# Attention: the reciprocal root of each head output's variance moves from ScalarE to GpSimd

## What was changed

The factor 1 / rms is computed on GpSimd instead of ScalarE. Before: a logarithm of var / 128 + eps and an exponential of -0.5 times that, two instructions on 128x4 in ScalarE's queue. After: an addition of 128 eps and a power of -0.5, two instructions on 128x4 in GpSimd's queue; the missing factor sqrt(128) is put into the constant that `keep_turned` multiplies by. The new instructions are issued in one loop with the DMAs of the casts, in the order of the steps: a unit's factor stands one step after its `close`. The places of `close`, `normalize`, `turn` and `keep_turned` stay.

```diff
     own.link(dve.tensor_scalar(out=k.cst[:, CC_SG:CC_SG + 1], in0=k.prm[:, PC_SG:PC_SG + 1],
-                               scalar1=(1.0 - LAMBDA_INIT), scalar2=None, op0=ALU.mult))
+                               scalar1=(1.0 - LAMBDA_INIT) * math.sqrt(P), scalar2=None, op0=ALU.mult))
...
-def pool_casts(k, pool):
-
-    piece = 0
+def cast_pieces(k):
     for src, dst, rows, sem in ((k.w_out_d, k.w_out_b, D, k.d_cast_out), (k.w_gate_d, k.w_gate_b, D, k.d_cast_gate),
                                 (k.w_up_d, k.w_up_b, D, k.d_cast_up), (k.w_down_d, k.w_down_b, D_FF, k.d_cast_down)):
         for r0 in range(0, rows, P):
-            pool.wait_ge(k.s_pv, CAST_AT + CAST_EVERY * piece)
-            pool.dma_start(out=dst[r0:r0 + P, :], in_=src[r0:r0 + P, :]).then_inc(sem, 16)
-            piece += 1
+            yield dst[r0:r0 + P, :], src[r0:r0 + P, :], sem
+
+
+def pool_attn(k, pool):
+
+    def rstd(u):
+        pool.wait_ge(k.s_var, u + 1)
+        if u:
+            pool.wait_ge(k.s_on, u)
+        pool.tensor_scalar(out=k.rs[:], in0=k.var[:], scalar1=P * EPS, scalar2=None, op0=ALU.add).then_inc(k.s_eps, 1)
+        pool.wait_ge(k.s_eps, u + 2)
+        pool.tensor_tensor(out=k.rs[:], in0=k.rs[:], in1=k.mhalf[:], op=ALU.pow).then_inc(k.s_rstdo, 1)
+
+    pool.memset(k.mhalf[:], -0.5).then_inc(k.s_eps, 1)
+    pieces = cast_pieces(k)
+    for g in range(NSTEP):
+        u, kt = divmod(g, NT)
+        if u and kt == close_at(u - 1) + 1:
+            rstd(u - 1)
+        if g >= CAST_AT and (g - CAST_AT) % CAST_EVERY == 0:
+            piece = next(pieces, None)
+            if piece:
+                pool.wait_ge(k.s_pv, g)
+                pool.dma_start(out=piece[0], in_=piece[1]).then_inc(piece[2], 16)
+    rstd(NU - 1)
...
-    def rstd(u):
-        act.wait_ge(k.s_var, u + 1)
-        act.activation(out=k.rs[:], in_=k.var[:], func=AF.Ln, scale=1.0 / P, bias=EPS).then_inc(k.s_lnv, 1)
-        act.wait_ge(k.s_lnv, u + 1)
-        act.activation(out=k.rs[:], in_=k.rs[:], func=AF.Exp, scale=-0.5).then_inc(k.s_rstdo, 1)
-
     strip(0)
     for g in range(NSTEP):
         exponentials(g)
         u, kt = divmod(g, NT)
-        if u and kt == close_at(u - 1) + 6:
-            rstd(u - 1)
         if kt == 20 and u + 1 < NU and UNITS[u + 1][1] == 0:
             strip(UNITS[u + 1][0])
-    rstd(NU - 1)
...
+                k.mhalf = right(st, "mhalf", [P, 4])
```

More of the change, by code:

```diff
@@ L1138, in build_nc @@
         k.s_farb, k.s_s, k.s_p, k.s_pv, k.s_mul = sem("far_bias"), sem("scores"), sem("exponentials"), sem("values"), sem("biased")
-        k.s_oo, k.s_close, k.s_var, k.s_lnv = sem("oo"), sem("close"), sem("variance"), sem("ln_var")
+        k.s_oo, k.s_close, k.s_var, k.s_eps = sem("oo"), sem("close"), sem("variance"), sem("var_eps")
         k.s_rstdo, k.s_on, k.s_tro, k.s_mixa = sem("rstd_o"), sem("on"), sem("turned"), sem("mixA")
@@ L1200, in build_nc @@
             k.farb = left(st_kv, "farb", [P, NH, 2])
-            pool_casts(k, pool)
             with contextlib.ExitStack() as st:
@@ L1220, in build_nc @@
                 sp_attn(k, sp)
+                pool_attn(k, pool)
                 pe_attn(k, pe)
```

## The program it belongs to

```python
def rms_norm(x, g):
    xf = x.astype(jnp.float32)
    y = xf * lax.rsqrt(jnp.mean(xf * xf, axis=-1, keepdims=True) + NORM_EPS)
    return (y * g.astype(jnp.float32)).astype(x.dtype)
...
        s1 = jnp.einsum('bhqd,bhkd->bhqk', q1_blk, k1).astype(jnp.float32) * scale + bias
        s2 = jnp.einsum('bhqd,bhkd->bhqk', q2_blk, k2).astype(jnp.float32) * scale + bias
        attn = jax.nn.softmax(s1, axis=-1) - lam * jax.nn.softmax(s2, axis=-1)
        return jnp.einsum('bhqk,bhkd->bhqd', attn.astype(v.dtype), v)
...
    o = rms_norm(o, subln_g) * (1.0 - lambda_init)
```

## The kernel as it stood

| | before |
|---|---|
| time, median of 3 runs | 2641.4 us (2640.89 to 2648.16) |
| profiled execution | 2640.73 us; slowest core's span 2639.3 us |
| spans of the 8 cores | 2625.7 to 2639.3 us |
| TensorE busy | 2373.8 us, 90% |
| ScalarE busy | 1608.6 us, 61% |
| VectorE busy | 1119.2 us, 42% |
| GpSimd busy | 102.4 us, 4%, 124 instructions |
| exponential without bias multiplication (L732), x840 | 857.8 us busy |
| exponential ahead of a bias multiplication (L727), x184 | 187.0 us busy |

### Profiler output for the unedited kernel

How to read it: one execution, slowest core, us unless ns; L and a number is a source line. 1 busy time by engine, 2 the same in 40 slices (tenths; PEclk the granted TensorE clock), 3 DMA queues, 4 the chain that set the end, 5 groups by cost and what they waited for, 6 DMA issues and landing times. The chain is left out here.

```text
span 2639.3 us, 48150 instructions; the slowest of 8 cores (2625.7 to 2639.3 us)
## 1 busy us (share of the span) xinstructions
PE 2373.8 (90%) x16914; PEld 1234.7 (47%) x17046; DVE 1119.2 (42%) x1595; ACT 1608.6 (61%) x2038; POOL 102.4 (4%) x124
## 2 busy tenths in 40 slices
PE   7988884888888888888888878999999999999998
PEld 3433432555555555555555543444444444444444
DVE  4887873444443435444344442323232323232322
ACT  3888887999998999999999961212121212122221
POOL 1212120000000000000000000000000000000000
PEclk9999997999999999999999998999999999999999
DMA  8445346121334221111111027353435353535241
GB/s 173 132 125 160 114 107 194 40 43 34 60 65 89 62 67 28 41 45 37 41 41 41 19 64 224 88 152 88 152 88 153 87 152 88 153 87 163 80 132 64
DMA packets 251341, 249.13 MB, mean 94 GB/s; under 512 B 10340, under 2 KB 209636, under 8 KB 249608
## 3 DMA queue, kind: packets, MB, share of 16 engines
q1 hardware_dynamic: 243944, 220.72, 28.9%
q0 software_dynamic: 7072, 25.17, 6.1%
q10 hardware_dynamic: 96, 0.16, 0.0%
HBM read 220.83 MB, written 69.75 MB: 110 GB/s over the span
## 5 line engine op out<-in xcount | busy, mean ns | idle before, releaser
L732 ACT ACTIVATE sb_PT<-ps_s,sb_farb 128x1024 bf16<-128x1024 f32 x840 | 857.8, 1152 | 26.6 <-PE ps_s L676 26.2
L691 PE MATMUL ps_o<-sb_Vt,sb_PT 128*128 128x129 bf16 x8192 | 655.7, 222 | 25.1 <-DVE sb_oo L775 12.1
L691 PEld LDWEIGHTS ps_o<-sb_Vt,sb_PT 128*128 128x128 bf16 x8192 | 472.3, 98 | 264.9 <-issue 260.4
L676 PE MATMUL ps_s<-sb_qT,sb_kT 64*128 64x512 bf16 x2048 | 404.7, 384 | 109.3 <-ACT sb_P L727 39.5
L1024 ACT ACTIVATE sb_sg<-ps_pg 128x512 f32<-128x512 f32 x176 | 105.1, 597 | 474.4 <-PE ps_pg L954 474.3
L1078 DVE TENSOR_TENSOR sb_actT<-ps_pu,sb_sg 128x512 bf16<-128x512 f32 x176 | 121.7, 692 | 478.7 <-PE ps_pu L962 472.7
L973 PE MATMUL ps_po<-sb_wd,sb_actT 128*128 128x512 bf16 x1377 | 307.8, 379 | 1.6
L765 DVE TENSOR_TENSOR sb_PT<-sb_P,sb_strip 128x1024 bf16<-128x1024 f32 x184 | 218.2, 1222 | 189.7 <-ACT sb_P L727 183.1
L1000 ACT ACTIVATE sb_sg<-sb_hblk 128x1024 f32<-128x1024 f32 x64 | 67.6, 1057 | 343.9 <-DVE sb_hblk L1035 343.9
L312 PE MATMUL ps_pj<-sb_nT,sb_w_in 128*128 128x512 bf16 x1001 | 250.7, 387 | 21.2 <-ACT sb_Vt L384 12.9
L676 PEld LDWEIGHTS ps_s<-sb_qT,sb_kT 64*128 64x128 bf16 x2048 | 123.7, 93 | 252.1 <-issue 222.3
(11 more groups left out here) (107 smaller groups left out, 1793.4 us busy)
## 6 DMA issues: line engine op xcount, KB each, us to landing
sb_wg<-w_gate_b SPq DMA_DIRECT2D x88, 512.0 KB, 4.2
sb_wu<-w_up_b SPq DMA_DIRECT2D x88, 512.0 KB, 5.6
sb_xt<-x SPq DMA_DIRECT2D x32, 512.0 KB, 5.1
sb_hblk<-x SPq DMA_DIRECT2D x32, 512.0 KB, 7.7
out<-sb_hblk SPq DMA_DIRECT2D x32, 512.0 KB, 2.7
sb_A<-a_s SPq DMA_DIRECT2D x32, 256.0 KB, 2.7
sb_U<-u_s SPq DMA_DIRECT2D x32, 256.0 KB, 3.2
sb_H<-h_s SPq DMA_DIRECT2D x32, 256.0 KB, 3.6
```

What stands on the lines that cost most here:

```text
L676: m = pe.matmul(k.ps_s[g % NSL][:, w, :], lhsT=k.kT[rows, h, kt * P:(kt + 1) * P], rhs=k.qT[rows, h, qb * TB:(qb + 1) * TB], start=True, s ...
L691: m = pe.matmul(out_region(k, r), lhsT=k.PT[g % NPT][:, w, s * P:(s + 1) * P], rhs=k.Vt[:, kt, h, 0:129], start=(kt == 0 and r % 3 == 0), ...
L732: act.activation(out=k.PT[g % NPT][:], in_=k.ps_s[g % NSL][:], func=AF.Exp, bias=k.farb[:, h, side:side + 1]).then_inc(k.s_p, 1)
```

## Expected

The prediction took ScalarE to bound the attention stage: -16.3 us for its two instructions, -5 for the hold at the transposes, +1 at the end, -20 us in all, 2621 us (2615 to 2631 in 8 of 10 cases).

## Measured

Change in run time: +0.47%.

The changed kernel is slower: 2658.2 us median against 2644.7 us for the kernel before in the same series of runs, ratio 1.0047, 95% interval 1.0030 to 1.0065. The forecast was 2621 us, and its range ended at 2631 us.

A forecast was written before the change was run, and what follows sets the result against it.

The forecast's parts named there:

- ScalarE's relief: Attention: logarithm and exponential leave ScalarE's queue, 16.8 us in all; 31 of 32 units count, saving 16.3 us.
- The time that GpSimd may use: Attention, between variance and scale: GpSimd's two instructions fit into the 4.05 us for which VectorE idled, at no cost.
- The hold at the transposes: Attention: an earlier factor ends TensorE's wait there and some 0.2 us of ScalarE idle time per unit; 5 us counted.
- The price of the two instructions: GpSimd's two added instructions on 128x4: short, as its 124 instructions average 0.8 us and most are far larger.
- The way to a slower kernel: Power on GpSimd far slower: with 5.5 us for both instructions, transposes held 1.6 us longer per unit, about 2675 us; chance 0.05.
- The end of the stage: Attention, behind the last unit: nothing hides GpSimd's two instructions, 1 us more than ScalarE needed there.

## Looking back

### Why the prediction was wrong

The main cause of the measured loss: the power on GpSimd takes 1.04 us, so that in most units the factor comes 1.82 us behind the variance, where it came 1.23 us behind it from ScalarE. TensorE, which does the transposes at a fixed place of its own program, stands still longer by just that difference, and ScalarE gets its next scores later. With a multiplication of the same shape for the power (0.20 us), which leaves out the inverse root, and all else as in the change, the kernel took 0.9967 of the time before, where the change took 1.0047.

Times "from close to close" are those from the start of one unit's `close`, VectorE's work that ends with the variance, to the start of the next one's, on core 2 where no other is named.

- **ScalarE's relief.** "Whatever leaves ScalarE's queue in such a stretch should shorten it one for one." This holds where ScalarE sets the pace up to the next unit. It was so in 7 of 31 units, with `close` at step 7 or 11, most of them 0.92 us shorter (38.72 to 37.80 us, 26.46 to 25.54 us from close to close), about half of it from the hold at the transposes (with the transposes two steps later and the factor still on ScalarE, the second stretch is 25.98 us on core 0) and half from the two instructions. In 20 others the chain behind the variance set the pace: variance, factor, scale, transposes, next scores. There ScalarE's two instructions lay on the path as latency, and replacing them by slower ones cost the difference, 0.59 us (34.75 to 35.34 us from close to close). In the last 4 a bias multiplication on VectorE stands ahead of the scale, which came 1.90 us behind the variance in both kernels.
- **The time that GpSimd may use.** This is the step that failed: the prediction let GpSimd's two instructions cost nothing in 31 units, since "they may use the 4.05 us for which VectorE idled". The 4.05 us were read from one unit with its `close` at step 11. In the 20 units with `close` at step 1 and no bias multiplication ahead of the scale it was 1.23 us as a rule, because there the variance itself is ready only just before ScalarE's logarithm, and GpSimd's two instructions take 1.82 us with the hand-overs from engine to engine. TensorE's wait at the transposes did not tell the two kinds of unit apart: it was 0.97 us in both. But VectorE's waits for the factor in the trace before (450 to 1570 us: total us, times, longest us) come to 1.96 us each, far from 4.05:

```profile
DVE sb_on L797 <- ACT sb_rs L739: 55.0, 28, 4.5
```

- **The hold at the transposes.** The prediction counted 5 us for it: "Once the factor is ready earlier this hold goes". In these 20 units the factor came later, and the hold grew from 0.97 to 1.55 us. The term itself was undersized: with the transposes two steps later and nothing else changed, attention was 15.6 us shorter, and the kernel took 0.9953 of the time before.
- **The price of the two instructions.** They were taken to be short, since the mean over GpSimd's 124 instructions, most of them far larger, is 0.8 us. The addition took 0.22 us, the power 1.04 us and a multiplication in its place 0.20 us: the operation set the time, not the shape.
- **The way to a slower kernel.** The prediction named it, a slow power, but priced it as if it needed 5.5 us for the two instructions. It needed more than what ScalarE's way had taken from the variance to the scale, 1.23 us.
- **TensorE's clock** was no term. Behind the longer waits the granted clock fell to 0.50 for 3.4 us in 9 units of core 2 instead of 2, about 1.2 us each in units without a bias multiplication ahead of the scale (36.5 us instead of 35.34 from close to close).
- **The end of the stage**, 1 us more, was right as far as the transposes: from the last variance to them it took 3.1 us instead of 2.1. But another 1.2 us follow, between the last copy and the output projection (1.61 us instead of 0.44). They stand in every kernel here that has the factor on GpSimd, with the power or without; the cause stays open.

The sum, as a mean over the 8 cores: the 20 units with the late factor are 18.1 us longer, of which 20 x 0.59 = 11.8 us are lateness, and the other 6.3 us go with 5.4 falls of the clock on a core, where there were none before; the 7 units are 6.6 us shorter, the 4 with a bias multiplication 0.5 us longer; the end adds 2.2 us and the stretch up to the first `close` 0.6 us. Together that is the 14.8 us by which attention is longer. (Core 2 by itself is only 8.9 us longer, 1138.7 to 1147.6 us, in part because two units of the kernel before were some 4 us longer there than on most cores.) The clock's share was tested by itself: with TensorE kept busy by 8 extra transposes before the wait, the factor as late as in the change and the clock at 1.00 behind the transposes, attention was 10.7 us shorter than in the change, some 8 us of it the clock's, and the kernel came to 1.0017 (0.9998 to 1.0035) of the time before.

The gain that was forecast exists, and is hidden by the order on TensorE: with the change and the transposes two steps later the kernel took 0.9916 of the time before, 2621 us. That this is the time that was forecast is luck: more than half of the gain comes from the later transposes, which alone gave 0.9953, and which the prediction did not have. A unit with `close` at step 1 then takes 33.83 us, against 34.28 us with the factor on ScalarE and the same shift: 0.45 us for ScalarE's two instructions, where the prediction counted 0.53.

### What to carry to other kernels

Before work moves to an idle engine, follow its result to the consumer: where the input is ready only just before the old engine takes it, and the consumer waits for the result today, added latency is paid, however idle the new engine and however busy the old one. Read the slack in each kind of iteration (here the place of `close` differs by the block of queries), and hold it against the total and the count of the wait. Where an engine with a fixed order waits for a result, moving the consumer later in that order comes first; only then is the relieved engine's time worth anything.

### What was not expected of the hardware

- On GpSimd a power on 128x4 f32 took 1040 ns and a multiplication of the same operands 200 ns.
- TensorE's granted clock fell to 0.50 behind 9 of 24 waits of 1.54 to 1.93 us on core 2, behind 2 of 4 waits of 1.71 to 1.72 us on that core in the kernel before, and behind none of the waits of 0.97 us there; with 8 extra transposes inside such waits it stayed at 1.00 behind them.
